# Index keys projected apart from the attention keys, three attention-key tiles in the first pass and five behind the index products

## What was changed

The 80 columns of index key and gate rank leave `w_a` and become weights of their own (`w_ig`). They are now the stationary operand, so their product with 512 tokens at a time comes out transposed, in banks 0 and 1; the index weights (4 columns) move to the index queries, which are projected during the same pass into bank 2. Of the attention keys only tiles 0 to 2 are projected in the first pass; tiles 3 to 7 follow the index products. The transposes of the index keys go. Index keys and queries are no longer scaled by the row norms before they are rounded: the norm of the query is put on the index weights (twice), and the norms of the keys are spread over the partitions by eight transposes and multiplied onto the scores and onto the gate-rank rows. For that the masked value goes from -3.0e38 to -1.0e30. ScalarE squares the attention keys as it evicts them, VectorE sums them between the counts of its search, later than before. The low rest of the index-query weights is made by GpSimd, pairwise during the pass, rather than by VectorE behind it. DMA order, places in SBUF and semaphores follow.

```diff
+EARLY = 3
+KEY_BANK = (3, 4, 5, 2, 3, 4, 5, 6)
+NORMS_IN = {1: (0, 1), 2: (2, 3), 3: (4, 5), 5: (6, 7)}
+SUM_AT = (1, 2, 3, 4, 5, 7, 9, 11)
+NORM_AT = (14, 15, 16, 17, 19, 20, 23, 24)
+QSS_AT = 25
...
+                if k == 0:
+                    sp.dma_start(w_ig[:, 0, :], d["w_ig"][:, 0, :]).then_inc(wig_in[0], 16)
...
-            sp.dma_start(w_iq[:, :, :], d["w_iq"]).then_inc(iq_in, 16)
+                if k == 0:
+                    load_w(0)
+                    sp.dma_start(w_ig[:, 1:K, :], d["w_ig"][:, 1:K, :]).then_inc(wig_in[1], 16)
+                else:
+                    load_w(k)
+                if k % 2 == 0:
+                    j = k // 2
+                    sp.dma_start(w_iq[:, 2 * j:2 * j + 2, :], d["w_iq"][:, 2 * j:2 * j + 2, :]).then_inc(iq_in[j], 16)
+                if k == 4:
+                    sp.dma_start(const[:, :], d["const"]).then_inc(ident_in, 16)
...
+            def index_keys(k, half):
+
+                pe.wait_ge(wig_ready, k + 1)
+                pe.wait_ge(hT_ready, 2 * k + half + 1)
+                cols = slice(512 * half, 512 * half + 512)
+                last = three(bank[half][0:IGW, :], wig_hi[:, k, :], wig_lo[:, k, :], hT_hi[:, k, cols], hT_lo[:, k, cols],
+                             k == 0, k == K - 1)
+                if k == K - 1:
+                    last.then_inc(ikgT_made, 1)
+
+            def index_queries(k):
+                pe.wait_ge(wiq_split, k // 2 + 1)
+                last = three(bank[2][:, 0:IQW], hT_hi[:, k, tiles(OWN)], hT_lo[:, k, tiles(OWN)], wiq_hi[:, k, :], wiq_lo[:, k, :],
+                             k == 0, k == K - 1)
+                if k == K - 1:
+                    last.then_inc(iq_made, 1)
+
+            def key_tile(t, k):
+                last = three(bank[KEY_BANK[t]][:, 0:AW], hT_hi[:, k, tiles(t)], hT_lo[:, k, tiles(t)], wk_hi[:, k, :], wk_lo[:, k, :],
+                             k == 0, k == K - 1)
+                if k == K - 1:
+                    last.then_inc(k_made, 1)
+
             for k in range(K):
+                if k == K - 1:
+                    index_queries(k - 1)
+                index_keys(k, 0)
+                if k == K - 1:
+                    pe.wait_ge(hT_ready, 2 * K)
+                    index_queries(k)
+                index_keys(k, 1)
+                if k % 2 == 0 and k >= 2:
+                    index_queries(k - 2)
+                    index_queries(k - 1)
                 pe.wait_ge(w_ready, k + 1)
-                for t in range(T):
-                    if t % 4 == 0:
-                        pe.wait_ge(hT_ready, 2 * k + t // 4 + 1)
-                    last = three(bank[t][:, 0:WA], hT_hi[:, k, tiles(t)], hT_lo[:, k, tiles(t)], wa_hi[:, k, :], wa_lo[:, k, :],
-                                 k == 0, k == K - 1)
-                    if k == K - 1:
-                        last.then_inc(a_made, 1)
+                for t in range(EARLY):
+                    key_tile(t, k)
                     if k == K - 1 and t == 0:
 
-                        pe.wait_ge(sq_added, 2 * K)
-                        for u in range(T):
-                            last = mm(bank[0][:, SSC + u:SSC + u + 1], sq_sum[:, tiles(u)], ones[:, :], start=False, stop=(u == T - 1),
-                                      skip_group_check=True)
-                        last.then_inc(ss_made, 1)
-
-
-            pe.wait_ge(a_kept, 1)
-            pe.wait_ge(wiq_split, 1)
-            for k in range(K):
-                last = three(bank[0][:, 0:IH * IDIM], hT_hi[:, k, tiles(OWN)], hT_lo[:, k, tiles(OWN)], wiq_hi[:, k, :], wiq_lo[:, k, :],
-                             k == 0, k == K - 1)
-            last.then_inc(iq_made, 1)
-
-
-            pe.wait_ge(const_in, SMALL)
-            for t in range(T):
-                pe.wait_ge(a_kept, max(t + 1, 4))
-                last = nc.tensor.transpose(bank[2 + t // 4][0:IGW, tiles(t % 4)], a_tok[:, t, 0:IGW], ident)
-                if t % 4 == 3:
-                    last.then_inc(ikgT_made, 1)
-            pe.wait_ge(iq_kept, 1)
-            pe.wait_ge(a_kept, T)
-            for h in range(IH):
-                last = nc.tensor.transpose(bank[4][0:IDIM, tiles(h)], iq_tok[:, h * IDIM:(h + 1) * IDIM], ident)
-            last.then_inc(iqT_made, 1)
+                        pe.wait_ge(iq_kept, 1)
+                        pe.wait_ge(ident_in, 16)
+                        for h in range(IH):
+                            last = nc.tensor.transpose(bank[2][0:IDIM, tiles(h)], iq_tok[:, h * IDIM:(h + 1) * IDIM], ident)
+                        last.then_inc(iqT_made, 1)
+
+
+            pe.wait_ge(sq_added, 2 * K)
+            for u in range(T):
+                last = mm(bank[5][:, SSC + u:SSC + u + 1], sq_sum[:, tiles(u)], ones[:, :], start=False, stop=(u == T - 1),
+                          skip_group_check=True)
+            last.then_inc(ss_made, 1)
...
-                    last = three(bank[(6, 4)[h % 2] + half], iq_hi[0:IDIM, h, :], iq_lo[0:IDIM, h, :], ik_hi[0:IDIM, cols],
+                    last = three(bank[(6, 0)[h % 2] + half], iq_hi[0:IDIM, h, :], iq_lo[0:IDIM, h, :], ik_hi[0:IDIM, cols],
                                  ik_lo[0:IDIM, cols], True, True)
                 last.then_inc(dots_made, 1)
 
 
-            shared_tile(0, 0, K - 2)
-            dots(0)
-            dots(1)
-            shared_tile(0, K - 2, K)
-            dots(2)
-
-            pe.wait_ge(gg_kept, 2)
+            def spread_norms():
+
+                pe.wait_ge(rstd_ready, 1)
+                pe.wait_ge(dots_relu, IH - 1)
+                for t in range(T):
+                    last = nc.tensor.transpose(bank[6 + t // 4][:, tiles(t % 4)], rstd[:, t:t + 1].broadcast_to([P, P]), ident)
+                last.then_inc(norms_made, 1)
+
+            for h in range(IH):
+                dots(h)
+            spread_norms()
+            for t in range(EARLY, T):
+                if t == T - 1:
+                    pe.wait_ge(gg_scaled, 1)
+                elif t > EARLY:
+                    pe.wait_ge(k_kept, t - EARLY)
+                for k in range(K):
+                    key_tile(t, k)
+
+
+            pe.wait_ge(dots_relu, IH)
+            shared_tile(0)
             own_chunk(0)
-            dots(3)
             own_chunk(1)
...
-            act.wait_ge(iq_in, 16)
-            act.wait_ge(hT_ready, 2 * K)
-            act.wait_ge(sq_added, 2 * K)
-            run(flat(wiq_hi[:, :, :]), flat(w_iq[:, :, :]), ACT.Copy).then_inc(wiq_rounded, 1)
-            act.wait_ge(rstd_ready, 1)
-            for t in range(T):
-                act.wait_ge(a_made, t + 1)
-                run(a_tok[:, t, :], bank[t][:, 0:WA], ACT.Copy, scale=rstd[:, t:t + 1]).then_inc(a_kept, 1)
+                if i % 4 == 1:
+                    j = i // 4
+                    pair = slice(2 * j, 2 * j + 2)
+                    act.wait_ge(iq_in[j], 16)
+                    run(flat(wiq_hi[:, pair, :]), flat(w_iq[:, pair, :]), ACT.Copy).then_inc(wiq_rounded, 1)
 
             r_own = rstd[:, OWN:OWN + 1]
             act.wait_ge(iq_made, 1)
-            run(iq_tok[:, :], bank[0][:, 0:IH * IDIM], ACT.Copy, scale=r_own).then_inc(iq_kept, 1)
+            run(iq_tok[:, :], bank[2][:, 0:IQW], ACT.Copy).then_inc(iq_kept, 1)
             for half in range(2):
                 act.wait_ge(ikgT_made, half + 1)
-                run(ik_hi[0:IDIM, 512 * half:512 * half + 512], bank[2 + half][0:IDIM, :], ACT.Copy).then_inc(ik_rounded, 1)
+                act.wait_ge(x_squared, 2 * K)
+                run(ik_hi[0:IDIM, 512 * half:512 * half + 512], bank[half][0:IDIM, :], ACT.Copy).then_inc(ik_rounded, 1)
             act.wait_ge(iqT_made, 1)
-            run(flat(iq_hi[0:IDIM, :, :]), bank[4][0:IDIM, :], ACT.Copy).then_inc(iq_rounded, 1)
+            act.wait_ge(sq_added, 2 * K)
+            run(flat(iq_hi[0:IDIM, :, :]), bank[2][0:IDIM, :], ACT.Copy).then_inc(iq_rounded, 1)
+            act.wait_ge(ones_ready, 1)
+            run(ikgT[GP:IGW, :], flat(ps[GP:IGW, 0:2, :]), ACT.Copy).then_inc(gg_kept, 1)
...
+            act.wait_ge(rstd_ready, 1)
+            for t in range(T):
+                act.wait_ge(k_made, t + 1)
+                if t == T - 1:
+                    round_own(0)
+                r, src = rstd[:, t:t + 1], bank[KEY_BANK[t]][:, 0:AW]
+                run(k_tok[:, t, :], src, ACT.Copy, scale=r)
+                if t >= 2:
+                    act.wait_ge(k_added, t - 1)
+                run(ksq[:, t % 2, :], src, ACT.Square, scale=r).then_inc(k_kept, 1)
+            for m in range(1, RING):
+                round_own(m)
...
-            dve.wait_ge(wiq_rounded, 1)
-            vec.tensor_tensor(flat(wiq_lo[:, :, :]), flat(w_iq[:, :, :]), flat(wiq_hi[:, :, :]).bitcast(F32), ALU.subtract).then_inc(wiq_split, 1)
-
-            dve.wait_ge(ss_made, 1)
-            vec.tensor_scalar(rtmp[:, :], bank[0][:, SSC:SSC + T], 1.0 / D, EPS, ALU.mult, ALU.add).then_inc(ms_ready, 1)
-
-            def sum_keys(t):
```

(132 more changed lines are left out.)

43 lines of the change are left out of this document (18 added, 25 removed).

## What the kernel has to compute

```python
h = rms_norm(x, norm_g)                       # x is 1024 x 1024, float32
proj = h @ w_in
(aq, ak, av, az, iq, ik, iw, pu, pz, gq, gk, gv, gg, gz) = split_columns(proj)
q = rms_norm(aq.reshape(B, S, 6, 64), att_q_gain) * (64 ** -0.5)
k = rms_norm(ak.reshape(B, S, 6, 64), att_k_gain)
iw = iw * (4 ** -0.5)
# indexer: 4 index heads of 64, one shared index key of 64
s = relu(einsum('bqhd,bsd->bqhs', iq, ik))
score = einsum('bqhs,bqh->bqs', s, iw)        # causal, then the top 256 keys of each query
...                                           # softmax attention over the chosen keys
glog = log_sigmoid(gg @ gla_w_gate + gla_b_gate) / 16    # gg: 16 columns, gated linear attention
y = concat([ya, yb, yc], -1) @ w_out
return x + y
```

## The kernel as it stood

| | |
|---|---|
| time, median of 3 runs | 246.27 us (243.12 to 246.48) |
| profiled execution, its own time | 242.32 us |
| its span, slowest core (core 5) | 240.6 us |
| spans of the eight cores | 234.5 to 240.6 us |
| TensorE busy | 225.4 us (94%), 1325 matmuls |
| VectorE busy | 181.9 us (76%) |
| ScalarE busy | 123.2 us (51%) |
| GpSimd busy | 174.5 us (73%) |
| granted TensorE clock of core 5, mean | 0.936 |

### Profiler output for the unedited kernel

The page is one execution under the profiler, slowest core; times in us unless marked ns, Lnnn a source line. Parts: engine busy times, 40 slices in busy tenths (PEclk is TensorE's granted clock), DMA queues, the critical chain, the costliest instruction groups (busy, mean ns, idle before and its releaser), DMA issues.

```text
span 240.6 us, 3768 instructions; the slowest of 8 cores (234.5 to 240.6 us)
## 1 busy us (share of the span) xinstructions
PE 225.4 (94%) x1325; PEld 199.4 (83%) x1325; DVE 181.9 (76%) x331; ACT 123.2 (51%) x233; POOL 174.5 (73%) x161
## 2 busy tenths in 40 slices
PE   7699999999999999999899999953999999999994
PEld 6488888999689899999789989943788888999773
DVE  0499996249999999999999999999459895551122
ACT  2665583054566776536583749960525464522210
POOL 1589559879986996999997877899999998000020
PEclk9889999999999999999999999996559999999999
DMA  5999823853543354232334532661783996011002
GB/s 110 278 319 236 263 76 77 143 153 90 131 114 94 104 147 103 80 96 78 103 105 157 143 98 68 109 216 31 233 204 107 256 264 221 0 33 57 0 0 87
DMA packets 16899, 31.18 MB, mean 130 GB/s; under 512 B 2401, under 2 KB 9074, under 8 KB 16626
## 3 DMA queue, kind: packets, MB, share of 16 engines
q1 hardware_dynamic: 16882, 30.96, 46.8%
HBM read 30.43 MB, written 0.52 MB: 129 GB/s over the span
## 4 chain that ended last, share of the span: by engine, by line
DVE 48%; PE 43%; issue 4%; DMA 2%; ACT 1%; SPq 0%; DVEq 0%; ACTq 0%
DVE relus L1068 17%; PE ps L382 9%; PE ps L383 8%; PE ps L384 8%; PE ps L675 5%; PE ps L654 4%; DVE a_tok L1075 3%; DVE cand L1088 3%; DVE ksq L1029 3%; DVE scores L1058 2%; DVE xu_lo L1141 2%; PE ps L718 2%; PE ps L644 2%; PE ps L677 2%; DMA x_raw<-in_xT 2%
## 5 line engine op out<-in xcount | busy, mean ns | idle before, releaser
L1252 POOL TENSOR_TENSOR own_lo<-raw,own_hi 128x384 fp32r<-128x384 f32 (+2 forms) x40 | 52.8, 1335 | 11.7 <-ACT own_hi L795 11.3
L1068 DVE TENSOR_SCALAR_CACHE_REDUCE relus<-scores,cand 128x1024 uint8<-128x1024 f32 x32 | 40.6, 1269 | 0.0
L795 ACT ACTIVATE own_hi<-raw 128x384 fp32r<-128x384 f32 (+2 forms) x40 | 22.9, 579 | 14.0 <-PE ps L384 8.0
L675 PE MATMUL ps<-kd,xu_hi 128*128 128x384 f32 x56 | 21.2, 429 | 6.5 <-DVE xu_lo L1141 6.3
L382 PE MATMUL ps<-wa_hi,hT_hi 128*128 128x468 f32 x64 | 24.7, 385 | 1.9 <-DVE hT_lo L1012 1.9
L383 PE MATMUL ps<-wa_lo,hT_hi 128*128 128x468 f32 x64 | 24.8, 387 | 0.0
L384 PE MATMUL ps<-wa_hi,hT_lo 128*128 128x468 f32 x64 | 24.6, 384 | 0.0
L1141 DVE SCALAR_TENSOR_TENSOR xu_lo<-xu_raw,rstd,xu_hi 128x512 fp32r<-128x512 f32 x14 | 18.9, 1357 | 5.7 <-ACT xu_hi L846 5.7
L1012 DVE SCALAR_TENSOR_TENSOR hT_lo<-x_raw,norm_g,hT_hi 128x512 fp32r<-128x512 f32 x16 | 15.0, 936 | 8.3 <-ACT hT_hi L764 8.3
L1361 POOL TENSOR_TENSOR wo_lo<-wo_raw,wo_hi 128x1024 fp32r<-128x1024 f32 x8 | 20.4, 2545 | 0.7
L382 PE MATMUL ps<-wg_hi,hT_hi 128*128 128x288 f32 x64 | 19.3, 301 | 0.3 <-PE ps L384 0.2
(11 more groups left out here) (240 smaller groups left out, 675.1 us busy)
## 6 DMA issues: line engine op xcount, KB each, us to landing
x_raw<-in_xT SPq DMA_DIRECT2D x16, 256.0 KB, 5.5
raw<-in_w_own SPq DMA_DIRECT2D x16, 256.0 KB, 2.7
wo_raw<-in_w_out SPq DMA_DIRECT2D x8, 512.0 KB, 5.4
xu_raw<-in_x SPq DMA_DIRECT2D x14, 256.0 KB, 5.6
raw<-in_w_a SPq DMA_DIRECT2D x8, 234.0 KB, 4.8
raw<-in_w_own SPq DMA_DIRECT2D x8, 224.0 KB, 2.7
raw<-in_w_own SPq DMA_DIRECT2D x8, 192.0 KB, 2.5
raw<-in_w_gv SPq DMA_DIRECT2D x8, 192.0 KB, 2.5
```

The source lines that it names most:

```text
L675: mm(bank[c][:, 0:2 * GKW], xu_hi[:, i % 2, tiles(c)], flat(kd[:, t, :, :]), start=first, stop=final, skip_group_check=True)
L795: run(own_hi[m % RING][:, 0:own_width(m)], raw[:, i % RAW, 0:own_width(m)], ACT.Copy).then_inc(own_rounded, 1)
L1068: link(vec.tensor_scalar(out=seen[:, 0:S], in0=scores[:, :], scalar1=threshold, scalar2=None, op0=op, op1=ALU.add, accum_out=cnt[:, :]))
L1252: gp.tensor_tensor(own_lo[m % RING][:, 0:width], raw[:, (NSHARED + m) % RAW, 0:width], own_hi[m % RING][:, 0:width].bitcast(F32), ALU.subt ...
```

## Measured

The edit cost 3.1% of the run time.

The changed kernel takes 252.1 us (median of four runs, 251.0 to 252.8); the kernel before takes 245.0 us (243.1 to 246.5) in runs beside it. The ratio is 1.031 with a 95% interval of 1.020 to 1.042: slower by 3%. The forecast of 242.5 us, 236 to 248.5 us, missed.

The account below looks back on a forecast made before the run. The prediction took TensorE to bound the kernel almost from end to end and costed the change in its columns. Its terms, +4 +3 -3 -6 -1, were summed to about -3 to -4 us, giving 242.5 us, range 236 to 248.5 us.

Parts of the forecast that it names:

- The added work: First pass and five late key tiles: about 27 plus 21 us of TensorE work against about 44 before, some 4 us added.
- Waits in the first pass: First pass: no longer paced by TensorE, VectorE works until about 42 us, so roughly 3 us of waiting are added.
- The clock: TensorE at 60 to 80 us: clocks of 0.59 and 0.55, with the wait before some 8.6 us lost; perhaps 6 us go.
- The search's head start: VectorE's search: starts some 15 us earlier, but hardly any TensorE work waits for its end; worth perhaps 1 us.
- the rival that came near: First pass and late tiles at half clock, GpSimd's splits late: about 251 us; slower by over 2% had chance 0.14.
- +4 +3 -3 -6 -1: In us: added TensorE work, waiting in the pass, earlier wait for index keys and queries gone, clock loss gone, earlier search.

## Afterwards

### Why the prediction was wrong

**The main cause.** TensorE runs out of own weights, the weights of the core's own projections, at 141 to 145 us and then runs at a lower clock, because the operations that settle ties on VectorE now fall on two gate splits and the query norms on GpSimd. The stretch of TensorE's program that this falls in, from the products of the pooling mixer to the first suffix sums of the linear attention's gates, grew from 7.2 to 13.5 us on core 3. With those operations left out, the changed kernel took 246.0 us instead of 252.1 us, beside 244.4 us for the kernel before. With the same operations kept and moved 10.8 us later, the stretch was 7.2 us on all eight cores, and the single usable run took 246.8 us (the profiled one, 252.7 us, lost its time on one core, behind the stretch). GpSimd's program is the same in both, so its own order is not the cause. The forecast had no term for this: it said that the rest of the kernel, GpSimd's splits among it, was unchanged. That is the step that failed and that took the time out of the range. The forecast gain was lost without it, for with the operations left out the change was still at 1.006 of the time before (1.002 to 1.009), where a gain of nearly 4 us had been forecast; the steps below say where it went.

The Trainium skill, on the page "SBUF — State Buffer", section "SBUF: two separate sides", says that VectorE and GpSimd share a pair of ports as an exclusive lock, taken by VectorE operations with two SBUF inputs while GpSimd reads SBUF. The trace agrees with a lock: under the scan and the combinations two gate splits took 4.12 us, where they take 1.16 us under the counts, which read one tensor. That the lock rather than something else of these operations is at work was not isolated.

**The added work: about right.** Five late key tiles were put at 21 us of TensorE work; on core 0 they took 20.9 us (54.0 to 74.9 us).

**Waits in the first pass: far under-sized.** I put 27 us of work and 3 us of waiting there and took VectorE for the pace-setter. On core 3 the pass took 39.3 us, from 6.5 us to the norm sums at 45.8 us, so 12 us more than the 27 us of work rather than 3. The forecast's own reading asked for more: 30 us from the 8.4 us at which the pass began before end at 38 us, and it had VectorE at work until about 42 us. TensorE waited 3.7 us for the low half of the input and another 3.5 us for key weights, and its granted clock from 8 to 46 us was 0.91. GpSimd makes eight extra small splits and four large ones of the query weights in the pass and ends its last key split at 43.1 us, VectorE its last input half at 39.6 us. With 7.4 us of TensorE work taken out of the pass, the pass ended 0.5 us earlier on core 3 and the time stayed at 252.3 us: what is moved from the pass to behind it hardly shortens the pass and lengthens what follows. With five key tiles in the pass rather than three the kernel took 248.6 us. Only half the expected gain came, since the pass ended 1.2 to 2.7 us later and three cores of the profiled run still met part of the stall.

**A new link that I did not read off the diff.** The sums of key squares were put between the counts of the search. ScalarE needs them to free its two square buffers, and rounds own weights behind them. With 7.5 us of TensorE work taken out behind the pass, the kernel took 255.2 us, and TensorE's first gate logits (the first products from the gate rank, shortly behind the late key tiles) still came at 84.8 us or later: on core 0 TensorE waited twice for 3.2 us for own weights. By the forecast's sum the gate logits came no later than before; they came 9 to 18 us later on cores 0, 2, 3 and 5.

**The clock: read from the wrong core.** I credited 6 us for the half clock at 60 to 80 us and 3 us for the wait ahead of it, both from the slowest core, number 5. That wait is 1.2 us there, not 3 (core 5 before; us in total, times, longest):

```profile
PE ps L382 <- DVE iq_lo L1046: 1.2, 1, 1.2
```

Core 3 before had a clock of 1.00 in both windows. After the change core 3 had 0.50 at 50 to 60 us, and core 0 had 0.66 at 80 to 90 us. On core 3 that gain could not come; on core 0, which had 0.73 and 0.59 at 60 to 80 us before and 1.00 after, it came, and part of it went again at 80 to 90 us.

**The search's head start: right to be there, far too small.** I put 1 us, as hardly any TensorE work seemed to wait for its end. In fact the state products, which start at 165.6 to 167.5 us on cores 0, 2, 3 and 5 before the change, wait for what VectorE does behind the search: 10.8 us of extra counts in the kernel before cost 10.2 us. The change does take this wait away, 5.6 us of it and 6.1 us of half clock behind it on core 3. By stretches core 3 changes by +17.9 us to the first gate logits, -1.3 from there to the pooling mixer's products, +6.3 in the stall, -0.1 to the own products, -5.6 in the wait, -6.1 to the last attention product and +0.1 behind it, +11.2 us in all; core 0, with next to nothing to give back, by +14.3 us. The medians differ by less, 7.1 us, for the profiled run before, 242.3 us, lay below its median of 245.0 us.

**The sum, and the rival that came near.** The forecast's terms, +4 +3 -3 -6 -1, make -3 us; the time named took nearly 4 us off. The other side that it named, about 251 us from a half clock in the pass and in the late tiles and from late splits, is near the 252.1 us measured, but partly by luck. Core 3 did have 0.50 at 50 to 60 us and GpSimd was late with key weights; the stall at 141 to 145 us and what is given back ahead of the state products were not in it.

### What to carry to other kernels

When a change frees an engine earlier, look at what that engine does next and at which engine it falls on: here VectorE had 15 us of slack after the search, and its head start cost 6 us through GpSimd. Work beside a stretch that another engine paces can be free, and moving it out then adds to what follows and takes little off the stretch. And read waits and clocks on all cores before crediting a gain: the slowest core showed half clocks at 60 to 80 us and at 170 to 180 us, core 3 only the later one.

### What the runs showed of the hardware that was not expected

- Two GpSimd splits of 128x192 take 1.16 us beside VectorE's counts (128x1024, one input, 1.27 us each) and 4.12 us beside a 128x1024 scan and combinations. The scan itself took 2.29 us in the kernel before on core 3 and 3.27 us in the changed one. In the kernel before, two own splits (128x384) beside it took 4.59 us, and TensorE did not wait: what such a slowing costs depends on which work it falls on.
- Adding 10.8 us of work to VectorE behind the search made the kernel before slower by 10.2 us, and on seven of eight cores the changed kernel faster: spans of 241.1 to 245.5 us as against 245.3 to 250.8 us. Its time, 246.8 us as against 252.1 us, is a single run.
- Taking work out can cost time: with 7.5 us less to do behind the pass TensorE waited 10.3 us in all for own weights on core 0, as against 5.6 us after the change, and the kernel was 3.1 us slower than the change (255.2 against 252.1 us). With 7.4 us less to do inside the pass, the granted clock at 50 to 60 us was 0.50 to 0.55 on all eight cores, where it had been 0.50 on four and 1.00 on four.
